# Two orders at the end of a two-block kernel: the last pair's query tiles reversed, and the banks of the output transposes

## The diff under test

The last pair's query tiles run from tile 7 down to tile 0, where they ran from 0 up to 7; the other seven pairs keep their order. Every engine takes the tile's number from one function. The places where the other pairs' outputs are split stay at the same steps, so each stands beside another width. In the output stage the transposed rows go to banks 0 and 1, or 2 and 3, of PM in turn, with two semaphores of their own (o_tr: transposed, o_ev: copied out), and no longer through a unit of PU; the row sums, which write bank 0, wait until the seventh tile is copied out.

```diff
--- before.py
+++ after.py
@@ -162,6 +162,13 @@
 
 SB_PAIRS = SBH // 2
 SB_STEPS = SB_PAIRS * TT
+
+
+def query_tile(s):
+
+    return s % TT if s // TT < SB_PAIRS - 1 else TT - 1 - s % TT
+
+
 OUT_HIGH_AT = {57: 0, 58: 1, 59: 2, 60: 3, 61: 4, 62: 5, 63: 6}
 
 X0 = DI
@@ -468,6 +475,8 @@
         v_tr = sem("values_transposed")
         v_ev = sem("values_staged")
         o_xn = sem("final_rows_scaled")
+        o_tr = sem("final_tile_transposed")
+        o_ev = sem("final_tile_token_major")
         o_st = [sem("out_stored0"), sem("out_stored1")]
 
         block = ctx.enter_context(nc.Block())
@@ -1398,9 +1407,9 @@
 
             def scores(s):
 
-                pair, qt = s // TT, s % TT
+                pair, qt = s // TT, query_tile(s)
                 b = pair % 2
-                if qt == 0:
+                if s % TT == 0:
                     pe.wait_ge(sl_landed[b], 32 * (pair // 2 + 1))
                     if pair:
                         pe.wait_ge(q_next, 2 * pair)
@@ -1422,13 +1431,13 @@
                 pe.wait_ge(s_a, n + 1)
                 if n:
                     pe.wait_ge(s_ev, n)
-                for c in range(n // 2 % TT + 1):
+                for c in range(query_tile(n // 2) + 1):
                     last = nc.tensor.transpose(PM[:, c // 4, (c % 4) * P:(c % 4 + 1) * P],
                                                s_w[:, n % 3, c * P:(c + 1) * P], ident[:, :])
                 last.then_inc(s_tr, 1)
 
             def values(k):
-                qt, b = k % TT, k // TT % 2
+                qt, b = query_tile(k), k // TT % 2
                 pe.wait_ge(s_ev, 2 * k + 2)
                 if k:
                     pe.wait_ge(s_o, k)
@@ -1480,17 +1489,19 @@
 
             def out_transposes(k):
                 pe.wait_ge(o_xn, k + 1)
-                up = unit_open()
+                if k >= 2:
+                    pe.wait_ge(o_ev, k - 1)
                 for t in range(TT):
-                    last = nc.tensor.transpose(PU[:, up, t // 4, (t % 4) * P:(t % 4 + 1) * P],
+                    last = nc.tensor.transpose(PM[:, 2 * (k % 2) + t // 4, (t % 4) * P:(t % 4 + 1) * P],
                                                n_x[:, k % 2, t * P:(t + 1) * P], ident[:, :])
-                unit_close(last)
+                last.then_inc(o_tr, 1)
 
             for t in range(KD):
                 feat_unit(panel_ready(), 0, P, KD, hH, hL)
                 if t:
                     out_transposes(t - 1)
             out_transposes(KD - 1)
+            pe.wait_ge(o_ev, KD - 1)
             row_sums()
 
 
@@ -1972,7 +1983,7 @@
                 pc.n += 1
 
             def keeps(n):
-                qt, hd = n // 2 % TT, n % 2
+                qt, hd = query_tile(n // 2), n % 2
                 w = (qt + 1) * P
                 act.wait_ge(s_s, n + 1)
                 if n >= 3:
@@ -1980,7 +1991,7 @@
                 af(s_keep[:, n % 3, T - w:T], unit_ps(hd)[:, 0:w], ACT.Sigmoid, scale=-HD ** -0.5).then_inc(s_sg, 1)
 
             def evacuate(n):
-                w = (n // 2 % TT + 1) * P
+                w = (query_tile(n // 2) + 1) * P
                 act.wait_ge(s_tr, n + 1)
                 if n >= 3:
                     act.wait_ge(s_pv, (n - 3) // 2 + 1)
@@ -2036,8 +2047,9 @@
             out_high(7)
 
             def out_tile(k):
-                p = unit()
-                free(af(f_out[:, :, k * P:(k + 1) * P], unit_ps(p).rearrange("p (t c) -> p t c", c=P), ACT.Copy))
+                act.wait_ge(o_tr, k + 1)
+                af(f_out[:, :, k * P:(k + 1) * P], PM[:, 2 * (k % 2):2 * (k % 2) + 2, :].rearrange("p a (t c) -> p (a t) c", c=P),
+                   ACT.Copy).then_inc(o_ev, 1)
 
             for t in range(KD):
                 if 1 <= t < KD - 1:
@@ -2050,8 +2062,7 @@
             out_tile(KD - 1)
             root_columns().then_inc(c_root, 1)
             act.wait_ge(o_inv, 1)
-            tp, tn = uc.at(-1)
-            act.wait_ge(unit_free[tp], tn + 1)
+            act.wait_ge(o_ev, KD)
             for t in range(1, TT, 2):
                 af(f_out[:, t, :], f_out[:, t, :], ACT.Copy, scale=rt[:, 0, t:t + 1]).then_inc(o_sc[1], 1)
 
@@ -2757,10 +2768,10 @@
                 V.tensor_tensor(s_w[:, n % 3, 0:w], s_keep[:, n % 3, T - w + 1:T + 1], keep, ALU.subtract).then_inc(s_a, 1)
 
             def gated(k):
-                pair, qt = k // TT, k % TT
+                pair, qt = k // TT, query_tile(k)
                 b = pair % 2
                 ve.wait_ge(s_pv, k + 1)
-                if qt == 0 and pair:
+                if k % TT == 0 and pair:
                     ve.wait_ge(z_m, 2 * pair)
                     if pair >= 2:
                         ve.wait_ge(o_stored[b], 16 * (pair // 2))
@@ -2795,16 +2806,11 @@
                 free(V.scalar_tensor_tensor(xT[:, t, :], unit_ps(p), m("s_g", t), xT[:, t, :], ALU.mult, ALU.add))
                 tp, tn = uc.at(-1)
                 ve.wait_ge(unit_free[tp], tn + 1)
-                if t:
-                    skip()
                 if t >= 2:
-                    lp, ln = uc.at(-3)
-                    ve.wait_ge(unit_done[lp], ln + 1)
+                    ve.wait_ge(o_tr, t - 1)
                 V.tensor_scalar(n_x[:, t % 2, :], xT[:, t, :], v("final_g_2", t), None, ALU.mult).then_inc(o_xn, 1)
-            skip()
             ve.wait_ge(c_root, cr.next())
-            tp, tn = uc.at(-1)
-            ve.wait_ge(unit_free[tp], tn + 1)
+            ve.wait_ge(o_ev, KD)
             V.reciprocal(rt[:, 0, 0:TT], rt[:, 0, 0:TT]).then_inc(o_inv, 1)
             ve.wait_ge(o_inv, 1)
             for t in range(0, TT, 2):
```

## The computation

```python
def _stick_breaking(q, k, v):
    s_len = q.shape[1]
    scale = SB_HEAD_DIM ** -0.5
    outs = []
    for i in range(s_len // SB_BLOCK):
        lo, hi = i * SB_BLOCK, (i + 1) * SB_BLOCK
        z = jnp.einsum('bthd,bshd->bhts', q[:, lo:hi], k[:, :hi]).astype(jnp.float32) * scale
        mask = ((lo + jnp.arange(SB_BLOCK))[:, None] > jnp.arange(hi)[None, :])[None, None]
        log_keep = jnp.where(mask, jax.nn.log_sigmoid(-z), 0.0)
        after = lax.cumsum(log_keep, axis=3, reverse=True) - log_keep
        log_a = jnp.where(mask, jax.nn.log_sigmoid(z) + after, -jnp.inf)
        a = jnp.exp(log_a).astype(v.dtype)
        outs.append(jnp.einsum('bhts,bshd->bthd', a, v[:, :hi]))
    return jnp.concatenate(outs, axis=1)

def _sb_mixer(h, k, v, in_w, out_w):
    b, s, _ = h.shape
    qz = h @ in_w
    q = qz[..., :SB_WIDTH].reshape(b, s, SB_HEADS, SB_HEAD_DIM)
    z = qz[..., SB_WIDTH:]
    o = _stick_breaking(q, k, v).reshape(b, s, SB_WIDTH)
    return (o * jax.nn.silu(z)) @ out_w
...
        x = x + gate[:, None, :] * y
    return _rmsnorm(x, final_g)
```

## Where the time went without the edit

| | |
|---|---|
| time, median of 3 runs | 3279.99 us (3274.71 to 3284.03) |
| profiled execution, own time | 3279.21 us |
| its span in the trace | 3277.6 us |
| TensorE (PE) busy | 3086.4 us, 94% |
| VectorE (DVE) busy | 1723.4 us, 53% |
| ScalarE (ACT) busy | 1022.5 us, 31% |
| GpSimd (POOL) busy | 384.9 us, 12% |
| mean granted TensorE clock | 0.97 |

### One profiled run, no edit

One profiled execution on the slowest core, in us unless ns is written; L12 is line 12 of the kernel. 1 busy time (PEld: TensorE's weight loads), 2 busy tenths in 40 slices (PEclk: granted clock), 3 DMA queues, 4 the chain that ended last, 5 costly groups with the idle time before them and its releaser, 6 DMA issues.

```text
span 3277.6 us, 40734 instructions
## 1 busy us (share of the span) xinstructions
PE 3086.4 (94%) x16829; PEld 2416.0 (74%) x16829; DVE 1723.4 (53%) x1817; ACT 1022.5 (31%) x1263; POOL 384.9 (12%) x425
## 2 busy tenths in 40 slices
PE   4999899999999999999998999999979999999977
PEld 4886566666778888888776787878767876666666
DVE  5424673554244444444376756657454226677752
ACT  3122434454121111111134424325232114444432
POOL 0001000000101111110010202011011002233310
PEclk8999999999999999999989999999979999999998
DMA  6433000000113333331113324232221321212201
GB/s 218 123 116 84 30 1 1 1 1 7 55 60 117 100 105 115 110 114 45 40 45 93 103 66 134 71 116 84 86 75 33 103 90 52 65 36 62 84 14 64
DMA packets 241707, 239.40 MB, mean 73 GB/s; under 512 B 11702, under 2 KB 207123, under 8 KB 241555
## 3 DMA queue, kind: packets, MB, share of 16 engines
q1 hardware_dynamic: 219024, 163.34, 16.4%
q0 software_dynamic: 16080, 54.30, 5.4%
q10 hardware_dynamic: 6450, 19.57, 1.5%
HBM read 210.83 MB, written 26.35 MB: 72 GB/s over the span
## 4 chain that ended last, share of the span: by engine, by line
PE 82%; DVE 10%; issue 3%; ACT 3%; DMA 2%; SPq 0%; ACTq 0%; POOL 0%; DVEq 0%; POOLq 0%
PE PU L813 16%; PE PU L815 16%; PE PU L814 16%; PE PU L1115 3%; PE PU L1070 2%; PE PM L1438 2%; PE PU L1416 2%; PE PM L1137 2%; PE PM L1426 2%; PE PM L1124 2%; PE PM L1458 2%; PE PM L1460 2%; DMA seg<-decay_sums 1%; PE PM L1459 1%; PE PU L827 1%
## 5 line engine op out<-in xcount | busy, mean ns | idle before, releaser
L813 PE MATMUL PU<-hH,w_hi_t 128*128 128x512 f32 x2000 | 790.9, 395 | 8.6 <-DVE xT L2795 3.6
L815 PE MATMUL PU<-hH,w_lo_t 128*128 128x512 f32 x2000 | 781.8, 391 | 0.0
L814 PE MATMUL PU<-hL,w_hi_t 128*128 128x512 f32 x2000 | 781.0, 391 | 0.0
L2075 DVE TENSOR_TENSOR w_lo_t<-w_raw,w_hi_t 128x1024 fp32r<-128x1024 f32 x189 | 244.2, 1293 | 461.0 <-ACT w_hi_t L1516 446.9
L813 PEld LDWEIGHTS PU<-hH,w_hi_t 128*128 128x128 f32 x2000 | 376.1, 188 | 90.0 <-issue 6.7
L815 PEld LDWEIGHTS PU<-hH,w_lo_t 128*128 128x128 f32 x2000 | 375.5, 188 | 81.4
L814 PEld LDWEIGHTS PU<-hL,w_hi_t 128*128 128x128 f32 x2000 | 376.0, 188 | 77.1
L1516 ACT ACTIVATE w_hi_t<-w_raw 128x1024 fp32r<-128x1024 f32 x173 | 180.8, 1045 | 459.8 <-PE PU L815 355.4
L2474 DVE SCALAR_TENSOR_TENSOR xT<-PU,mod,xT 128x1024 f32<-128x1024 f32 x120 | 154.0, 1284 | 202.9 <-PE PU L815 202.9
L2754 DVE TENSOR_TENSOR_SCAN s_keep<-s_keep,zero 128x256 f32<-128x256 f32 (+7 forms) x128 | 177.7, 1388 | 2.0 <-POOL s_keep L771 2.0
L771 POOL TENSOR_SCALAR_AFFINE_SELECT s_keep<-s_keep 128x128 f32<-128x128 f32 x128 | 108.7, 864 | 505.2 <-ACT s_keep L1980 504.5
(11 more groups left out here) (360 smaller groups left out, 4919.5 us busy)
## 6 DMA issues: line engine op xcount, KB each, us to landing
ada_w<-in_ada_w_dram POOLq DMA_DIRECT2D x64, 384.0 KB, 4.1
w_raw<-in_w_gu_dram SPq DMA_DIRECT2D x44, 512.0 KB, 3.7
w_raw<-in_m_in_w_dram SPq DMA_DIRECT2D x40, 512.0 KB, 3.8
ada_w<-in_w_ada_dram POOLq DMA_DIRECT2D x32, 512.0 KB, 4.4
seg<-decay_sums SPq DMA_DIRECT2D x32, 512.0 KB, 4.5
w_raw<-in_w_down_dram SPq DMA_DIRECT2D x22, 512.0 KB, 3.3
w_raw<-in_w_in_dram SPq DMA_DIRECT2D x17, 512.0 KB, 3.9
ada_w<-in_w_ada_dram SPq DMA_DIRECT2D x16, 512.0 KB, 19.3
```

Source lines behind the costliest of these rows:

```text
L813: mm(PU[0:width, up, half, :], whi, aH[:, k, cols], start=k == 0, stop=False)
L814: mm(PU[0:width, up, half, :], whi, aL[:, k, cols], start=False, stop=False)
L815: last = mm(PU[0:width, up, half, :], wlo, aH[:, k, cols], start=False, stop=k == kt - 1)
L2075: V.tensor_tensor(w_lo_t[:, p, 0:w], w_raw[:, p, 0:w], w_hi_t[:, p, 0:w].bitcast(F32), ALU.subtract)\
```

## Forecast, written ahead of the run

VectorE was taken as busy nearly without a gap in the last pair, with TensorE waiting for its sum in the projection. Savings of 2.0 + 3.6 = 5.6 us gave 3274.4 us, range 3269 to 3280.

## On the chip

New time over old: 0.9975, so close to no change.

| | before | after |
|---|---|---|
| time, median of 15 runs | 3276.86 us (3272.46 to 3284.03) | 3268.41 us (3262.14 to 3272.76) |
| profiled execution: own time, span | 3279.21, 3277.6 us | 3270.67, 3269.0 us |
| mean granted TensorE clock | 0.97 | 0.967 |

The ratio is 0.9975, with a 95% interval of 0.9967 to 0.9983: 8.2 us faster (5.6 to 10.8), where 5.6 us were forecast.

What follows compares the result with a forecast made beforehand.

Steps and rivals of the forecast that it cites:

- The tail of the last pair: End of the last pair: with the narrowest tile last, VectorE's waits for wide transposes and values shrink; 2.6 us saved.
- The weight split behind the first narrow step: Last pair: with wide tiles first, VectorE's wait for a weight split is hidden; 1.9 us saved.
- The wide steps: Last pair: wide values outlast the next tile's narrower weights, so VectorE waits twice, about 1 us each; 2 us lost.
- The prediction's way to a slower kernel: Last pair: at half clock VectorE waits 2 to 3 us in five widest steps, giving 3284 us; slower: 0.02.
- The banks: Output projection: transposes leave PU, so TensorE's six waits for VectorE's sum all go; 3.6 us saved.
- The clock at the start of the projection: Start of the output projection: TensorE's narrow steps before it may leave its clock low; 0.5 us lost.
- The row sums at the end: After the projection tiles: the row sums wait for an earlier copy already done before them; no cost.

## Looking back

### Why the prediction was right in its sign and too small in its size

The kernel became 8.2 us faster (ratio 0.9975, 0.9967 to 0.9983), where 5.6 us were forecast. The main cause is idle time that went in two places, VectorE's in the last pair of heads and TensorE's in the output projection. Through the last pair VectorE's waits fell from 8.1 to 1.1 us and the stretch from 62.1 to 54.8 us; in the output projection six tiles took 0.84 us less each, 5.1 us in all. In time the banks alone gave a ratio of 0.9989 (0.9980 to 0.9998). The order alone gave 0.9998 (0.9989 to 1.0007) and 0.9988 (0.9978 to 0.9998) in two timings, so its share is shown clearly by the traces and only barely by the times. Of the gap between the forecast 3274.4 and the measured 3268.4 us, 3.1 us are the median of the first three runs, on which the forecast stood, and not the mechanism.

**The tail of the last pair.** The prediction put the end on a narrow tile at 2.6 us. It gave 3.0: the waits of 0.34 and 2.68 us both went, as the last transpose and value matmuls fit behind copies that VectorE had to do anyway. Right.

**The weight split behind the first narrow step.** With wide tiles first it was to be hidden behind VectorE's own work. Forecast 1.9 us; VectorE had waited 1.95 us there, and 0.18 us right behind it, and neither is left. Right.

**The wide steps: the step that failed.** The prediction gave 2 us back for two waits of VectorE behind wide value matmuls, and took them at the clock of 0.50 that the boundary had before. Neither wait came, and the 1.79 us wait that was there went as well: 3.8 us on the other side of the sum. The clock was not a property of the place. Before, TensorE did four narrow score matmuls (0.49 us) and stood idle for 3.14 us, and the next 8 transposes and 28 value matmuls ran at half clock, 1.97 and 3.26 us. After, the scores are wide (1.99 us), the idle time is 1.65 us, and the same work takes 1.09 and 1.75 us:

```profile
3095.07 1.99 PE L1425 MATMUL PU<-s_k,s_q 64*128 64x512 f32 x8
3098.70 1.09 PE L1435 MATMUL PM<-ident,s_w 128*128 128x128 f32 x8 [1.65 <-DVE s_w L2768]
3099.72 1.75 PE L1447 MATMUL PM<-s_at,s_v 128*64 128x128 f32 x28
```

In all five executions that began the last pair with the wide tile the idle time there was 1.65 us and the eight transposes took 1.09 us. In both that had narrow scores and nothing added it was 3.14 us, and they took 1.97 us. The kernel before with three score matmuls more at that point, whose results nobody reads, and nothing else, had the clock at 1.00 and none of the 1.79 us wait, and its last pair took 59.4 us. The Trainium skill, "TensorE: Matmul & The Clock Gate", "Part 1: The HAM clock gate", says that the array's clock is either 1.2 or 2.4 GHz, set by how busy TensorE has been of late; this case's trace agrees, with 1.97 us at a granted clock of 0.50 and 1.09 us at 1.00 for the same eight transposes.

That step also failed in its reasoning on the widths. In a descending order every step is only one block narrower than the one before, so VectorE always has nearly a full step of its own while TensorE multiplies the wide values. It is the drop from 1024 to 128 wide that leaves it without. With tile 7 first and then tiles 0 to 6, in one execution, the drop came one step later, the waits were 1.00 and 3.04 us behind it, and the stretch took 61.2 us: only the full reversal removes the drop. At the clock of 1.00, the wide steps showed no wait. Where the clock fell in them they did: 1.03 us in one of two executions with the order alone, 1.05 us in the kernel with both changes and TensorE kept busy. The prediction's way to a slower kernel, wide steps at half clock for 12 us, was seen only so far: 1 us, in two of the four executions with the reversed order.

**The banks.** The prediction took the waits of TensorE for VectorE's sum, which went when the transposed rows left the units of PU: six times 0.60 us, 3.6 us. The tiles gave 5.1 us. The mechanism was right and the term too small, as the wait is not all of the stop. TensorE's timeline before, and then after:

```profile
3190.18 1.04 PE L1485 MATMUL PU<-ident,n_x 128*128 128x128 f32 x8
3191.81 0.47 PE L813 MATMUL PU<-hH,w_hi_t 128*128 128x512 f32 x1 [0.60 <-DVE xT L2795]
```

```profile
3184.78 1.04 PE L1495 MATMUL PM<-ident,n_x 128*128 128x128 f32 x8
3185.58 0.47 PE L822 MATMUL PU<-hH,w_hi_t 128*128 128x512 f32 x1
```

From the first transpose to the next tile's first matmul it is 1.63 us before and 0.80 us after, 0.83 us. The missing 0.23 us is overlap: after, the matmul starts 0.24 us before the transposes' end in the trace, and before, it started behind it. VectorE shows the same in the last pair: without a wait its instructions start 0.08 us before the end of the one ahead, and five waits gone at 0.08 us each are the 0.4 us by which the stretch fell more than the waits. So in both places the removal gave more than the idle time.

**The clock at the start of the projection.** Forecast 0.5 us lost to a clock that the narrow steps leave low; the first tile took 13.1 us in place of 12.6. The direction holds: the three executions with the narrow end and nothing added took 13.0 to 14.0 us, the four with a wide end 11.3 to 12.9. That the two profiled executions differ by just 0.4 us is partly luck, since 11.3 and 12.6 us were measured with the same instructions at the end. With matmuls whose results nobody reads in the narrow steps and ahead of the projection it took 11.5 us. How much of the low clock comes of the narrow steps, and how much of the 2.74 us wait that every kernel has ahead of the projection, stays open.

**The row sums at the end.** Forecast: nothing. They took 1.1 us more, of TensorE's own time and not of a wait for the seventh tile's copy: the matmuls on n_sq took 6.89 us, where they had taken 5.80. The clock fell sooner: 0.50 from 3249 us on, 2 us into the row sums, where in the kernel before it was 0.77 between 1.4 and 4.4 us into them. The kernel before, and then after:

```profile
3258.33 5.80 PE L912 MATMUL PM<-ones,n_sq 128*128 128x1 f32 x32
```

```profile
3247.01 1.84 PE L921 MATMUL PM<-ones,n_acc 128*128 128x1 f32 x16
...
3248.71 6.89 PE L921 MATMUL PM<-ones,n_sq 128*128 128x1 f32 x32
```

From the last tile to the reciprocal it was 11.8 to 12.1 us in three traces with the new banks. With the old ones it was 10.1 to 10.8 us in four traces and 12.4 us in a fifth. So the loss can be scatter of the clock in single executions, or a price of the banks of about 1 us; no run separates them.

**What stays open.** Behind the first 1024-wide scan ahead of the last pair the traces give 10.9 us for both changes, and the timing gives 8.2 (5.6 to 10.8). With the order alone they give 3.3 and 7.4 us, and the timings 0.7 and 3.9. Part of that gap is the stretch ahead of the last pair, with the same instructions in every kernel: it took 3090.4 to 3098.5 us in eight traces, a spread as large as the whole effect. Whether its mean differs between the kernels, one or two traces each can't tell. The share of the order in time is therefore known only roughly: 2.3 us from its own two timings, with 2 us either way, and 4.6 us as what is left of 8.2 when the 3.6 of the banks are taken off, with nearly 4 us either way.

### What to carry to other kernels

Where two engines work in turn on steps of growing size, and the sizes start again at the smallest, look at the drop: the engine with the small step has nothing to cover the other's large one. Sizes that fall to the smallest at the end remove the drop and shorten the last chain at once; moving the drop by one step only moves the wait. When a change is priced with durations from a stretch at a low clock, ask first what the engine did before that stretch, since the change may alter just that; and price a wait on the engine that sets the pace by comparing starts with starts, since here the removal gave more than the idle time: 0.83 us for a wait of 0.60.

### What the runs showed of the hardware that was not expected

- TensorE's clock fell to half after short idle times, when little work lay before them. In this place 3.14 us (twice) and 2.14 us of idle time after 0.49 us of narrow scores were each followed by eight transposes in 1.97 us; 1.65 us (in all five executions with the wide tile first) and 1.43 us after more score work were followed by 1.09 us. It also differed between executions: after an equal wait of 1.90 us, seven transposes and then 32 value matmuls took 0.98 and 1.97 us in the kernel after, and 0.98 and 3.17 us with the order alone.
- The same instructions ahead of the last pair took 3090.4 to 3098.5 us. One visible piece: from 2695 to 2710 us the mean granted clock was 1.00 in the kernels before and after, and 0.77 in one with the order alone, where nothing was changed. The Trainium skill, "TensorE: Matmul & The Clock Gate", "Part 1: The HAM clock gate", says that the monitor runs freely and doesn't start over with a kernel, so that the moment at which the clock changes shifts from run to run; these traces are in line with that, but don't isolate it.
- Matmuls whose results nobody reads paid for themselves within a stretch, in one execution each: 2.7 us less in the last pair of the kernel before, some 0.5 of them far behind the added work, and 1.6 us less in the first tile of the changed one. A gain in the kernel's time was not measured.
